# Issuing the up matrices of the expert rounds from the Activation engine's queue

### What does this kernel compute?

```python
def expert_block(args):
    xb, e = args
    hb = jax.nn.silu(xb @ w_gate[e]) * (xb @ w_up[e])   # 1024 -> 512, twice
    return hb @ w_down[e]                               # 512 -> 1024

h = h + gla_mixer(rmsnorm(h, gla_norm[0]), ...)
h = h + hier_moe(rmsnorm(h, ffn_norm[0]), ...)          # 32 experts
k_sh, v_sh, c_sh = shared_kv(h, ...)
h = h + fox_mixer(rmsnorm(h, fox_norm[0]), k_sh, v_sh, c_sh, ...)
h = h + hier_moe(rmsnorm(h, ffn_norm[1]), ...)          # 32 experts
return rmsnorm(h, final_norm)
```

### What was edited?

SP no longer issues the up pieces (k = 4 to 7) of the rounds after the first one of a layer. ScalarE (`act`) issues them on its own DMA queue, at the end of its work on the round before, when it has waited for both halves of the down product and copied them out. The up pieces of a layer's first round, all gate and down pieces, and everything in the overflow rounds stay with SP.

```diff
                 def whole(rd):
                     for k in range(PIECES):
+                        if JB <= k < RING:
+                            continue
                         if k < RING:
                             await_left(ph, Round(rd.it, rd.off - 1), k + JB)
...
                 second = Round(0, 1)
                 for k in range(PIECES):
+                    if JB <= k < RING:
+                        continue
                     if k < RING:
                         await_left(ph, first, (2, 3, 4, 5, 8, 9, 10, 11)[k])
...
+            def ups(ph, rd):
+                for k in range(JB, RING):
+                    dst, arrived, _ = ph.home(rd, k)
+                    w = expert_w_up[ph.layer].rearrange("e (p c) n -> p e (c n)", c=DC)
+                    act.dma_start(dst.unsqueeze(1), w[:, bass.ds(rd.times(JB, k - JB), 1), :]).then_inc(arrived, 16)
+
             def rounds(ph):
-                with act.Fori(0, ph.n_rounds // UNROLL) as it:
+                def body(rd, following=None):
...
+                    for half in range(2):
+                        act.wait_ge(ph.y_full, at_round(r, 2, half + 1))
+                        a.copy(y_e[:, half * HALF:(half + 1) * HALF], PS[:, 2 + half, :]).then_inc(ph.y_ready, 1)
+                    if following is not None:
+                        ups(ph, following)
+
+                if ph.overflow:
+                    ph.rounds(act, body)
+                    return
+                body(Round(0, 0), Round(0, 1))
+                with act.Fori(0, ph.n_rounds // UNROLL - 1) as it:
                     for u in range(UNROLL):
...
+                        body(Round(it, 1 + u), Round(it, 2 + u))
+                body(Round(ph.n_rounds // UNROLL - 1, 1))
```

More of the change, by code:

```diff
@@ L1145, in router @@
                 a.activation(best_f[:, 3, :], best_f[:, 3, :], ACT.Exp).then_inc(sem("second_exp"), 1)
-            def rounds(ph):
-                with act.Fori(0, ph.n_rounds // UNROLL) as it:
-                    for u in range(UNROLL):
[L1150 to L1162, removed]
+            def ups(ph, rd):
[3 more added lines that the diff above has]
+                    act.dma_start(dst.unsqueeze(1), w[:, bass.ds(rd.times(JB, k - JB), 1), :]).then_inc(arrived, 16)
@@ new lines, in rounds @@
+            def rounds(ph):
+                def body(rd, following=None):
+                    r = ph.number(rd)
+                    act.wait_ge(ph.wsel_turned, ph.number(rd, 1))
+                    act.wait_ge(ph.combined, at_round(r, QUARTERS, 0))
+                    a.copy(wselT, PS[:, 6, 0:T]).then_inc(ph.wselT_ready, 1)
+                    act.wait_ge(ph.gate_full, ph.number(rd, 1))
+                    act.wait_ge(ph.hid_ready, r)
+                    a.activation(silu_g, PS[:, 0, :], ACT.Silu).then_inc(ph.silu_done, 1)
+                    act.wait_ge(ph.hid_turned, ph.number(rd, 1))
+                    a.copy(hidT.rearrange("p a b -> p (a b)"), PS[:, 6, :]).then_inc(ph.hidT_ready, 1)
+                    for half in range(2):
[8 more added lines that the diff above has]
+                with act.Fori(0, ph.n_rounds // UNROLL - 1) as it:
+                    for u in range(UNROLL):
+                        body(Round(it, 1 + u), Round(it, 2 + u))
+                body(Round(ph.n_rounds // UNROLL - 1, 1))
```

### What does the profiler show before the change?

How to read it: one execution, slowest core, us unless ns; L and a number is a source line. 1 busy time by engine, 2 the same in 40 slices (tenths; PEclk the granted TensorE clock), 3 DMA queues, 4 the chain that set the end, 5 groups by cost and what they waited for, 6 DMA issues and landing times.

```text
span 1242.3 us, 12809 instructions
## 1 busy us (share of the span) xinstructions
PE 879.8 (71%) x5315; PEld 442.2 (36%) x5315; DVE 194.8 (16%) x511; ACT 169.0 (14%) x350; POOL 79.5 (6%) x143
## 2 busy tenths in 40 slices
PE   7999995656565656475699999984738475655646
PEld 6655642122221212131475885641303131212222
DVE  2141411011010101010301143420101010101012
ACT  1343210010001000000310062210000010001002
POOL 1000076000000000000000000270000000000000
PEclk9999998788887878787899999997868696878788
DMA  9853669999999999999973335399999999999996
GB/s 349 301 213 137 270 268 428 428 426 428 429 427 428 429 429 427 429 429 411 386 283 139 136 136 204 134 428 428 428 428 427 428 429 429 428 427 430 428 420 239
DMA packets 65502, 444.19 MB, mean 358 GB/s; under 512 B 11545, under 2 KB 11553, under 8 KB 44978
## 3 DMA queue, kind: packets, MB, share of 16 engines
q1 hardware_dynamic: 64946, 443.56, 86.8%
q10 hardware_dynamic: 512, 0.02, 0.0%
HBM read 442.50 MB, written 1.05 MB: 357 GB/s over the span
## 4 chain that ended last, share of the span: by engine, by line
DMA 48%; PE 44%; SPq 3%; issue 2%; DVE 2%; ACT 1%; DVEq 0%; ACTq 0%
DMA ring<-in_expert_w_down_dram 18%; DMA ring<-in_expert_w_gate_dram 16%; DMA ring<-in_expert_w_up_dram 14%; PE ps L900 9%; PE ps L718 9%; PE ps L730 7%; PE ps L923 5%; PE ps L742 4%; PE ps L885 2%; SPq L457 2%; SPq L453 1%; PE ps L937 1%; PE ps L962 1%; PE ps L697 1%; PE ps L849 1%
## 5 line engine op out<-in xcount | busy, mean ns | idle before, releaser
L900 PE MATMUL ps<-ring,area 128*32 128x512 f32 x1792 | 232.4, 678 | 188.6 <-DMA ring<-in_expert_w_up_dram 168.9
L923 PE MATMUL ps<-ring,area 128*32 128x512 f32 x1024 | 140.9, 708 | 110.1 <-DMA ring<-in_expert_w_down_dram 107.4
L900 PEld LDWEIGHTS ps<-ring,area 128*32 128x32 f32 x1792 | 65.8, 123 | 345.9 <-issue 335.7
L923 PEld LDWEIGHTS ps<-ring,area 128*32 128x32 f32 x1024 | 37.9, 127 | 198.6 <-issue 191.3
L1539 DVE TENSOR_TENSOR h<-h,ps 128x512 f32<-128x512 f32 x64 | 44.0, 687 | 299.1 <-PE ps L962 299.1
L718 PE MATMUL ps<-xT,ring 128*128 128x256 f32 x384 | 83.5, 379 | 0.0
L1534 DVE TENSOR_TENSOR area<-area,ps 128x512 f32<-128x512 f32 x16 | 11.0, 687 | 443.6 <-PE ps L900 416.1
L937 PE MATMUL ps<-area,xn 128*128 128x128 f32 x512 | 62.9, 283 | 19.5 <-DVE area L1512 17.8
L718 PEld LDWEIGHTS ps<-xT,ring 128*128 128x128 f32 x384 | 72.9, 190 | 10.3 <-issue 0.5
L937 PEld LDWEIGHTS ps<-area,xn 128*128 128x128 f32 x512 | 60.0, 196 | 31.3 <-DVE h L1539 25.3
L962 PE MATMUL ps<-area 128*128 128x512 f32 x128 | 59.2, 605 | 0.0
(11 more groups left out here) (232 smaller groups left out, 682.4 us busy)
## 6 DMA issues: line engine op xcount, KB each, us to landing
ring<-in_expert_w_down_dram SPq DMA_DIRECT2D x64, 2048.0 KB, 21.6
ring<-in_expert_w_gate_dram SPq DMA_DIRECT2D x62, 2048.0 KB, 19.9
ring<-in_expert_w_up_dram SPq DMA_DIRECT2D x62, 2048.0 KB, 22.4
ring<-in_gla_w_in_dram SPq DMA_DIRECT2D x6, 2048.0 KB, 19.2
ring<-in_kv_w_dram SPq DMA_DIRECT2D x4, 2048.0 KB, 21.1
ring<-in_fox_w_in_dram SPq DMA_DIRECT2D x4, 2048.0 KB, 20.2
ring<-in_gla_w_out_dram SPq DMA_DIRECT2D x2, 2048.0 KB, 10.9
area<-in_expert_w_gate_dram SPq DMA_DIRECT2D x2, 2048.0 KB, 10.4
```

The costliest lines, as they stand in the source:

```text
L900: mm = pe.matmul(PS[quarter(j), a, :], xgT[:, c, quarter(j)], ws[j][:, c, :], start=(c == 0), stop=(c == DC - 1))
L923: mm = pe.matmul(PS[quarter(j), 2 + half, :], hidT[:, f, quarter(j)], w, start=(f == 0), stop=(f == FC - 1))
```

### What were the times without the change?

| | before |
|---|---|
| median of 3 runs | 1245.39 us |
| profiled execution | 1244.15 us |
| span of its core | 1242.3 us |
| PE (TensorE matmul) busy | 879.8 us (71%) |
| ACT (ScalarE) busy | 169.0 us (14%) |
| bytes moved | 444.19 MB, mean 358 GB/s |
| SP's DMA queue, share of 16 engines' span | 86.8% |
| chain that ended last | DMA 48%, PE 44%, SP's queue 3% |

### What was expected?

The prediction took the expert rounds to be bound by DMA bytes, which the change leaves alone: its terms summed to 0, with perhaps 1 us for small shifts at a layer's first rounds. It gave 1246 us, 8 times in 10 between 1240 and 1262.

### What happened to the run time?

New time over old: 1.0064, so slower.

| | before | after |
|---|---|---|
| median | 1243.36 us (13 runs) | 1250.89 us (13 runs, 1249.08 to 1255.69) |
| ratio after/before | | 1.0064, 95% interval 1.0053 to 1.0075 |
| span of the profiled execution | 1242.3 us | 1248.2 us |

The change made the kernel slower by 7.5 us.

What follows compares the result with a forecast made beforehand.

Steps and rivals of the forecast that it cites:

- no change as the likeliest: Whole kernel: a time within 0.3% of the kernel before, given a chance of 0.61.
- the second likeliest: Whole kernel: slower, given a chance of 0.28, against 0.11 for faster by over 0.3%.
- The expert rounds move 427 to 430 GB/s: Expert rounds: DMA engines busy nine tenths or more of every slice; four pieces take 19.6 us, a round 59 us.
- Up is asked for 1.2 us later, and that is hidden: After down's matmuls: ScalarE's two copies delay up's request some 1.2 us, hidden because gate has until 551.7 to land.
- Up's first bytes move less than 2.4 us after the request: ScalarE's queue: up starts in less than a small transfer's 2.4 us; first bytes at 544.5.
- Two queues share evenly, gate lands 7.2 us late, 26.9 us after down: While gate and up are in flight: gate's remaining 7.2 us of transfer take 14.4, so it lands at 558.9.
- The gate matmuls take 7.1 us: TensorE after gate lands: matmuls of 7.1 us, so down is issued at 566 instead of 558.8.
- The engines still have 3 us in hand when down begins to move, and nothing runs dry: End of up: down moves by about 568, gate and up finish at 571.3, down lands at 590.9 as before.
- The strongest way to slower: up gets more than half: Rival in 14 rounds: up takes two thirds, engines idle about 4 us each, 56 us, 1301 us; no separate chance given.
- A layer's last round is the same as the others: Last round of each layer: the same holds as in other rounds, with no shift.

### Why was the prediction right in its range and wrong in its side?

The main cause: with up on a second queue, gate shares its rate, lands 26.3 us after the last down instead of 19.7 (means of the rounds), and so down is asked for when only 4.6 us of up are still to land, not 12.1. The DMA rate dips behind that request, by 7.2 us in the sum of all rounds, and the kernel takes 7.5 us more (1250.89 against 1243.36). The forecast was 1246 us between 1240 and 1262, with no change as the likeliest: the time lies in the range, the side was the second likeliest. That the range held is partly luck: its width above came from a rival that is not what happened, a queue that takes two thirds, and its centre came from three runs of the kernel before with a median of 1245.39 us, 2 us above the median of 13.

- *The expert rounds move 427 to 430 GB/s.* Right but for a slice of 426 and the slices at the ends of the rounds; no term hangs on it.
- *Up is asked for 1.2 us later, and that is hidden.* Hidden it is, but the size was wrong. The request came 0.2 us after down's matmuls, as it didn't wait for the end of ScalarE's own copy. With all pieces on SP's queue and up asked for only after that copy, 0.7 us after down's matmuls, the kernel took 1243.14 us, and 1243.41 without the delay.
- *Up's first bytes move less than 2.4 us after the request.* Mis-sized the other way: up's first packet started 3.4 to 3.5 us after the request, made while SP's queue was full of gate. The two errors nearly cancel: up began to move 3.7 us after down's matmuls ended, where the forecast had 2.9.
- *Two queues share evenly, gate lands 7.2 us late, 26.9 us after down.* Right within 2 us: 25.2 to 28.0 us, 26.3 on average of 12 rounds. The Trainium skill (DMA: Bandwidth & Descriptors, "Queues, rings and completion order") says that each DMA engine takes turns between the queue rows that have work for it, a packet at a time. By that rule both queues get about a half, and the trace agrees: with packets of 16 KB on both, gate's queue had 39 to 51% of those that ended in the 7 us from 1 us after up's first packet on, 47% on average of 14 rounds. Sharing itself cost no rate: 422 to 438 GB/s while both were in flight in the round looked at.
- *The gate matmuls take 7.1 us.* Mis-sized. They took 9.0 us on average of 14 (7.4 before), because TensorE now idles 6 to 10 us ahead of them and was granted half its clock when they began (0.50 in the round looked at). I took the duration from a row in which TensorE had waited 1.2 us for gate, and moved gate by 7 us without asking what that idle time does to the clock. The row of down in the same round had shown it: as many matmuls of the same shape took 9.60 us after 8.77 us of idle time. With small matmuls that kept TensorE busy until gate came, they took 7.1 us in 9 of the 14, and the cost of the change fell from 7.5 to about 2 us (1239.9 us, against 1237.9 us for the kernel before with the same small matmuls).
- *The engines still have 3 us in hand when down begins to move, and nothing runs dry.* This is the step that failed. The size was near: 5.3 us in hand at the request and 3 when down moves were forecast, and 4.6 us at the request were measured, on average, with down's first packet 0.96 us behind it at the earliest. But work in hand is not full rate. In a round with 3.4 us of up still to land when down was asked for, the rate fell at once, to 262, then 369 GB/s in stretches of 2 us. In another one, with as much in hand and the request at 1031.86, it had fallen before it:

```profile
1030.00:1032.00 2.00, 1.79 (x20) 0.27 (x12) 0.00 (x0) 0.13 (x1) 0.00 (x0) 1.00 0.66 279
1032.00:1034.00 2.00, 0.00 (x0) 0.00 (x0) 0.00 (x0) 0.46 (x1) 0.00 (x0) 0.96 0.72 164
```

  The sixteen DMA engines don't come to the end of up together. In this round 14 of the 16 had reported their part of up's last piece as landed 0.5 us after the request, and the last one 3.2 us after it; at the request 3 of 16 had a packet in flight. In the kernel before, the 16 reports of a piece also spread over 1.7 to 3.0 us, but there 15 or more packets stayed in flight around every request for down in the rounds, so it cost nothing. So the forecast counted up's landing, which is the end of the last engine, where the end of the first one mattered.
- *The strongest way to slower: up gets more than half.* It had 53% of the packets on average and 61% at most, not two thirds, and gate landed on average no later than forecast for an even share. Yet the same end came: gate's matmuls end too late for down. With 3.6 us added behind gate the changed kernel took 1280.6 us, while the same work in the kernel before cost nothing. A late down was in the forecast, but only for a queue that takes more than its half; gate matmuls that took 2 us longer, and engines that end some 3 us before up has landed, brought it about at a nearly even share.
- *A layer's last round is the same as the others.* Nearly: from down's landing in the round before to the last down matmuls it took 0.6 us (layer 1) and 0.9 us (layer 0) more than before, which is what the other rounds lose.

The Trainium skill (DMA: Bandwidth & Descriptors, "Issuing engines are not separate DMA queues") says that starting DMAs from several engines saves only the sequencer's time, as they run on the same sixteen engines. By that rule there was nothing to win here: SP's four requests took 1.75 us in a round of 59 and the rate was at 428 GB/s already. The runs add what there was to lose.

### What carries over to other kernels?

In a stream that is bound by bytes, one queue is also an order: what is needed first lands first. Splitting it over two queues keeps the bytes and the rate, but delays the earlier batch, and all requests that hang on its use. So draw the chain "lands, is used, frees a buffer, next request" with the shared rates and with matmul durations at the clock that the new idle time will give, and count a few microseconds left in a queue as no cover. What is in hand lasts until the first DMA engine has done its part and not until the last: here 7.5 us were enough in the round looked at, 3.5 were not.

### What did the runs show that I had not expected?

- The end of a queue is uneven. With 3 to 4 us of up still to land, the rate was 164 to 369 GB/s instead of 428 in two of the rounds, and in one of them 14 of 16 DMA engines were done with up 2.7 us before the last.
- A request on ScalarE's queue, made while SP's queue was full, moved its first packet 3.4 to 3.5 us later; in the kernel that asked for up some 9 us later, when gate had all but landed, it was 1.0 us (up to 1.15) in 9 of 14 rounds.
- Four requests for down took SP 1.75 us in the kernel before, but 2.7 to 4.25 us in the changed one. I didn't find out why.
- Between the layers TensorE waits for something that the profile doesn't name, for some 4 us each time, once or twice. In the four kernels with added matmuls in the rounds it was once, and the stretch took 14.8 to 15.0 us, against 20.2 to 20.4 us in the kernels before and after. It explains why the kernel before gained 4.3 and 5.5 us from matmuls that do nothing. The packets point to the loading of instructions: in all eight kernels each of these waits ends 1.3 to 1.6 us after the end of a 16 KB packet on the DMA queue that the page calls "instruction". With a longer program such packets would fall elsewhere; that this is the cause is argued, and no run isolates it.
